# Values and gates of tiles 2 and 3 projected inside their own iterations, fillers reassigned, and the last two row tiles finished from PSUM

**Profile.** How to read it: one execution, slowest core, us unless ns; L and a number is a source line. 1 busy time by engine, 2 the same in 40 slices (tenths; PEclk the granted TensorE clock), 3 DMA queues, 4 the chain that set the end, 5 groups by cost and what they waited for, 6 DMA issues and landing times.

```text
span 830.3 us, 12685 instructions; the slowest of 8 cores (826.0 to 830.3 us)
## 1 busy us (share of the span) xinstructions
PE 767.1 (92%) x4232; PEld 380.1 (46%) x4232; DVE 438.6 (53%) x745; ACT 222.9 (27%) x392; POOL 275.3 (33%) x302
## 2 busy tenths in 40 slices
PE   0098989999999999999999999999999999999993
PEld 0033445544554555545544444444444444444661
DVE  0137354675787765475489833212124422278866
ACT  1111353436334465514431100111110011122321
POOL 2012244755655543111044300121210024344755
PEclk9999998999999999999999999999999999999997
DMA  8999989550202552355366500242421026434212
GB/s 149 197 177 217 175 243 197 122 137 5 76 21 77 137 119 77 82 120 124 57 144 154 134 1 0 77 99 54 99 55 25 1 77 151 78 77 127 93 74 113
DMA packets 19934, 85.96 MB, mean 104 GB/s; under 512 B 2464, under 2 KB 2720, under 8 KB 17056
## 3 DMA queue, kind: packets, MB, share of 16 engines
q0 software_dynamic: 8496, 43.52, 29.9%
q1 hardware_dynamic: 11376, 41.64, 14.7%
HBM read 116.08 MB, written 8.39 MB: 150 GB/s over the span
## 4 chain that ended last, share of the span: by engine, by line
PE 82%; DMA 9%; issue 3%; DVE 2%; POOL 2%; ACT 1%; DVEq 0%; POOLq 0%; ACTq 0%
PE ps L624 37%; PE ps L651 18%; PE ps L382 8%; PE ps L438 6%; PE ps L373 6%; DMA arena<-ada_w_l 6%; DMA arena<-x_l 4%; PE ps L390 2%; PE ps L445 2%; PE ps L507 1%; PE ps L481 1%; POOL arena L1238 1%; PE ps L547 0%; PE ps L549 0%; PE ps L533 0%
## 5 line engine op out<-in xcount | busy, mean ns | idle before, releaser
L624 PE MATMUL ps<-arena 128*128 128x512 bf16 (+1 forms) x1520 | 308.7, 363 | 0.0
L624 PEld LDWEIGHTS ps<-arena 128*128 128x128 bf16 x1520 | 148.6, 98 | 155.7 <-issue 1.7
L651 PE MATMUL ps<-arena 128*128 128x512 bf16 x704 | 154.6, 379 | 0.9 <-DVE arena L1066 0.9
L1066 DVE TENSOR_TENSOR arena<-ps,arena 128x512 bf16<-128x512 f32 (+1 forms) x95 | 61.8, 651 | 165.0 <-PE ps L624 149.8
L813 ACT ACTIVATE arena<-ps 128x512 f32<-128x512 f32 (+1 forms) x95 | 53.3, 564 | 308.3 <-PE ps L624 308.2
L651 PEld LDWEIGHTS ps<-arena 128*128 128x128 bf16 x704 | 68.8, 98 | 82.7 <-issue 1.2
L382 PE MATMUL ps<-arena 128*128 128x512 bf16 x384 | 86.8, 379 | 0.1
L373 PE MATMUL ps<-arena 128*128 128x512 bf16 x352 | 83.5, 386 | 3.2 <-ACT arena L705 2.3
L1328 POOL TENSOR_TENSOR arena<-arena 128x1024 bf16<-128x1024 f32 x22 | 52.5, 2388 | 102.1 <-PE ps L651 101.6
L1264 POOL DMA_DIRECT2D arena<-w_gu_l x37 | 21.6, 586 | 170.3 <-PE ps L624 165.0
L1112 DVE TENSOR_TENSOR arena<-ps,arena 128x512 f32<-128x512 f32 x62 | 42.2, 689 | 36.1 <-PE ps L651 35.9
(11 more groups left out here) (92 smaller groups left out, 737.4 us busy)
## 6 DMA issues: line engine op xcount, KB each, us to landing
arena<-w_gu_l POOLq DMA_DIRECT2D x37, 512.0 KB, 5.4
arena<-ada_w_l POOLq DMA_DIRECT2D x12, 1024.0 KB, 11.7
arena<-w_down SPq DMA_DIRECT2D x22, 512.0 KB, 3.7
arena<-x SPq DMA_DIRECT2D x16, 512.0 KB, 3.7
out<-arena SPq DMA_DIRECT2D x15, 512.0 KB, 2.7
arena<-w_in_l POOLq DMA_DIRECT2D x6, 1024.0 KB, 46.9
arena<-x_l POOLq DMA_DIRECT2D x2, 2048.0 KB, 26.2
arena<-x_l SPq DMA_DIRECT2D x2, 2048.0 KB, 17.0
```

The costliest lines, as they stand in the source:

```text
L624: ins = e.matmul(ps[pb + gu][:, 0:ncol], lhsT=wgu[w][:, gu, kc, :], rhs=h2T[b][:, kc, cs], start=(kc == 0), stop=(kc == 7))
L651: ins = e.matmul(ps[pb + half], lhsT=aT[:, tb, fi, t * 128:(t + 1) * 128], rhs=wd_s[:, fi, half * 512:(half + 1) * 512], start=(fi == 0), ...
L1066: e.tensor_tensor(out=aT[:, b, fi, cs], in0=ps[2 * (k % 2) + 1][:, 0:ncol], in1=sgate[k % 4][:, 0:ncol], op=ALU.mult).then_inc(s["dve_a"], 1)
```

**Starting point.**

| what | value |
|---|---|
| time, median of 3 runs (range) | 830.91 us (830.83 to 831.59) |
| profiled execution: its own time | 831.83 us |
| its span on the slowest core (all cores) | 830.3 us (826.0 to 830.3) |
| TensorE busy, share of the span | 767.1 us, 92% |
| VectorE, GpSimd, ScalarE busy | 438.6, 275.3, 222.9 us |
| TensorE's share of the chain that ended last | 82% |
| loads of an x part by the sync queue: size, median from issue to landing | 2048 KB, 17.0 us |
| loads of an adaLN weight block: size written, median from issue to landing | 1024 KB, 11.7 us |

**Computes.**

```python
mod = silu(c) @ ada_w + ada_b                      # shift, scale, gate, twice
h = x * (1 + scale_m) + shift_m
z = h @ w_in                                       # cg, xin, bg, q, k, v, g: 512 columns each
u = cg * xin
y_conv = bg * (w0 * u[t-2] + w1 * u[t-1] + w2 * u[t])
q, k = rotary(q), rotary(k) * 128 ** -0.5
r = head_groupnorm(retention(q, k, v))             # chunks of 128 rows, one state per head
mix = concat([y_conv, silu(g) * r]) @ w_out
x = layernorm(2 ** 0.25 * x + gate_m * mix)
h = x * (1 + scale_f) + shift_f
ff = (silu(h @ w_gate) * (h @ w_up)) @ w_down
x = layernorm(2 ** 0.25 * x + gate_f * ff)
```

**Change tried.** Before, v and g of all four first tiles are projected ahead of and inside iteration 1. After, only tiles 0 and 1 are; those of tiles 2 and 3 go through the general pair projection in iterations 2 and 3. The fillers move with them: the modulation of x block 2 goes from iterations 2 and 3 to iteration 4, the convolution groups of blocks 1 and 2 and the adaLN blocks to other iterations, with other banks for two of them. ScalarE normalises the heads of tile n - 1 within iteration n in all iterations (before, those of the first tiles at the beginning of the next one). Loads of the second gate row and of the third rotary table move from the start of the sync queue's order to its sixth iteration. At the end, tile 14 is added, measured and centred in PSUM as tile 15 was already, and GpSimd adds the bias of tile 14 after the rstd of tile 15 and not before it.

```diff
     F[0][0] = conv(4)
-    c = conv(5)
-    F[1] = [[], [], [c[0]], [c[1]] + ada(0) + [c[2]]]
-    for n in (2, 3):
-        c = conv(4 + n)
-        F[n] = [[c[0]] + x(2, 4 * n - 8, 4 * n - 7), ada(n - 1) + x(2, 4 * n - 7, 4 * n - 5), [c[1]] + x(2, 4 * n - 5, 4 * n - 4), [c[2]]]
-    c = conv(8) + conv(9) + conv(10) + conv(11)
-    F[4] = [[c[0]], [], [c[1]] + ada(3), []]
-    F[5] = [[c[2]], [], [c[3]] + ada(4), [c[4]]]
-    F[6] = [[c[5]], [], [c[6]] + ada(5), []]
-    F[7] = [[c[7]], [], [c[8]] + ada(6), [c[9]]]
-    F[8] = [[c[10]] + x(3, 0, 2), x(3, 2, 4), [c[11]] + ada(7), [("c1", 12)]]
-    F[8][2] = [c[11]] + x(3, 4, 8) + ada(7)
+    c = conv(5) + conv(6) + conv(7)
+    F[1] = [[c[0]], [c[1]], [c[2]], ada(0)]
+    F[2] = [[c[3]], [], [c[4]], ada(1)]
+    F[3] = [[c[5]], [], [c[6]], []]
+    F[4] = [[c[7]] + x(2, 0, 2), x(2, 2, 4), ada(2) + x(2, 4, 8), [c[8]]]
+    for n in (5, 6, 7):
+        c = conv(3 + n)
+        F[n] = [[c[0]], [], [c[1]] + ada(n - 2), [c[2]]]
+    c = conv(11)
+    F[8] = [[c[0]] + x(3, 0, 2), ada(6) + x(3, 2, 4), [c[1]] + x(3, 4, 8) + ada(7), [c[2], ("c1", 12)]]
     F[9] = [[("c2", 12)], [("c1", 13)], [("c3", 12)], [("c2", 13)]]
...
-    B = {("c1", 4): 0}
-    B.update({("ada", j): j + 1 for j in range(3)})
+    B = {("c1", 4): 0, ("ada", 0): 3, ("ada", 1): 0}
     B.update({("h2", g): (2, 3, 2, 3, 0, 1, 2, 3)[g] for g in range(8)})
...
                     e.wait_ge(s["dve_rb"], 4)
-                if it in (("ada", 0), ("ada", 1), ("ada", 2)):
-                    e.wait_ge(s["act_sg"], it[1] + 2)
+                if it == ("ada", 0):
+                    e.wait_ge(s["dve_rb"], 8)
+                if it == ("ada", 1):
+                    e.wait_ge(s["act_sg"], 1)
                 if it == ("h2", 0):
...
-            def first_gate(lo, hi):
-                e.wait_ge(d_win[6], 16)
-                for t in range(lo, hi):
-                    e.wait_ge(s["dve_rb"], 4 + t + 1)
-                    proj_first(t, 3, t).then_inc(s["pe_vg"], 1)
             for it in FILL[0][0]:
...
                     e.wait_ge(s["act_cs"], 5)
-                else:
-                    e.wait_ge(s["dve_yc"], t + 1)
+                e.wait_ge(s["dve_yc"], t + 1)
                 proj_first(t, 1, t).then_inc(s["pe_qk"], 1)
             e.wait_ge(d_win[5], 16)
-            for t in range(4):
-                if t < 2:
-                    e.wait_ge(s["dve_rb"], t + 2)
-                if t == 2:
-                    e.wait_ge(s["dve_yc"], 5)
-                proj_first(t, 2, (5, 6, 7, 4)[t]).then_inc(s["pe_vg"], 1)
+            for t in range(2):
+                e.wait_ge(s["dve_rb"], t + 2)
+                proj_first(t, 2, 5 + t).then_inc(s["pe_vg"], 1)
...
                 transpose_qk(n - 1)
-                if n == 1:
-                    first_gate(0, 2)
                 for it in before_S:
...
                 state(n - 1)
-                if n == 1:
-                    first_gate(2, 4)
                 for it in before_qk:
...
                     if n == 4:
-                        e.wait_ge(s["act_sg"], 4)
-                        e.wait_ge(s["dve_ada"], 3)
+                        e.wait_ge(s["act_sg"], 2)
+                        e.wait_ge(s["dve_ada"], 2)
                     proj_tok(n, 0, s["pe_qk"])
...
                 retention(n - 1)
-                if n == 1:
-                    e.wait_ge(s["act_v"], 4)
                 for it in before_vg:
                     fill(it)
-                if n >= 4:
+                if n == 1:
+                    e.wait_ge(d_win[6], 16)
+                    for t in range(2):
+                        e.wait_ge(s["dve_rb"], 4 + t + 1)
+                        proj_first(t, 3, t).then_inc(s["pe_vg"], 1)
+                if n >= 2:
                     e.wait_ge(s["act_sg"], n)
+                    if n == 2:
+                        e.wait_ge(s["dve_rb"], 8)
+                        e.wait_ge(s["dve_ada"], 1)
                     if n == NT - 1:
...
                 fill(it)
-            for t in range(4):
+            for t in range(2):
                 e.wait_ge(s["pe_vg"], t + 1)
-                v_evac(t, (5, 6, 7, 4)[t])
+                v_evac(t, 5 + t)
...
                 qk_evac(n - 1)
-                if n in (2, 3, 4):
-                    norm_heads(n - 2)
                 if 13 <= n < 15:
                     x1_norm(2 * n - 26)
-                if n == 1:
-                    for t in range(4):
-                        e.wait_ge(s["pe_vg"], 4 + t + 1)
-                        e.activation(out=sg_t[t], in_=ps[t], func=AF.Silu).then_inc(s["act_sg"], 1)
                 for it in before_S + before_qk:
...
                     fill(it)
-                if n >= 4:
-                    norm_heads(n - 1)
+                norm_heads(n - 1)
+                if n == 1:
+                    for t in range(2):
+                        e.wait_ge(s["pe_vg"], 3 + t)
+                        e.activation(out=sg_t[t], in_=ps[t], func=AF.Silu).then_inc(s["act_sg"], 1)
+                if n >= 2:
                     e.wait_ge(s["pe_vg"], 2 * n + 1)
...
             def x2_norm(n):
-                e.wait_ge(s["dve_lng2"], n + 1)
+                e.wait_ge(s["dve_lng2"], n + 1 if n < NT - 2 else NT)
                 e.wait_ge(s["pl_rstd2"], n + 1)
...
-            rotate(0, 0, 4)
-            rotate(1, 1, 5)
+            for t in range(2):
+                rotate(t, t, 4 + t)
             for dc in range(4, 8):
                 h_mod(1, dc)
-            rotate(2, 2, 6)
-            rotate(3, 3, 7)
+            for t in range(2, 4):
+                rotate(t, t, 4 + t)
...
-            def last_add(half):
-                n, pb = NT - 1, pair(("dn", 2, NT - 1))
+            def last_add(n, half):
+                pb = pair(("dn", 2, n))
                 hs = slice(half * 512, (half + 1) * 512)
...
-            def last_stats():
-                n, pb = NT - 1, pair(("dn", 2, NT - 1))
+            def last_stats(n):
+                pb = pair(("dn", 2, n))
                 B = l2[n % 2]
...
-            def last_center(half):
-                n, pb = NT - 1, pair(("dn", 2, NT - 1))
+            def last_center(n, half):
+                pb = pair(("dn", 2, n))
                 hs = slice(half * 512, (half + 1) * 512)
                 e.wait_ge(s["dve_mv2"], n + 1)
-                e.scalar_tensor_tensor(out=ps[pb + half], in0=ps[pb + half], scalar=l2[n % 2]["mv"][:, 0:1], in1=lng[:, hs],
+                e.wait_ge(d_out[n % 4], 16 * (n // 4))
+                to = xn3[n % 4][:, hs] if n < NT - 1 else ps[pb + half]
+                e.scalar_tensor_tensor(out=to, in0=ps[pb + half], scalar=l2[n % 2]["mv"][:, 0:1], in1=lng[:, hs],
                                        op0=ALU.subtract, op1=ALU.mult).then_inc(s["dve_lng2"], 1)
...
                 e.wait_ge(s["pl_rstd2"], n + 1)
-                e.wait_ge(s["dve_lng2"], n + half + 1)
-                e.wait_ge(d_out[n % 4], 16 * (n // 4))
+                e.wait_ge(s["dve_lng2"], NT + half + 1)
                 e.scalar_tensor_tensor(out=xn3[n % 4][:, hs], in0=ps[pb + half], scalar=l2[n % 2]["rstd"][:, 0:1], in1=lnb[:, hs],
...
                     down_add(p[1], p[2], pair(p))
-                elif p[0] == "dn" and p[2] < NT - 1:
+                elif p[0] == "dn" and p[2] < NT - 2:
                     down_add(2, p[2], pair(p))
...
                     centre = None
-            last_add(0)
-            last_add(1)
-            last_stats()
-            last_center(0)
-            last_center(1)
+            for n in (NT - 2, NT - 1):
+                last_add(n, 0)
+                last_add(n, 1)
+                last_stats(n)
+                last_center(n, 0)
+                last_center(n, 1)
             last_finish(0)
...
                 e.wait_ge(s["act_rn"], 4 * n + 4)
+                e.wait_ge(s["act_sg"], n + 1)
                 e.wait_ge(s["pe_try"], n)
...
                 gate_mul(n - 1)
-                if n < 7:
-                    e.wait_ge(s["pe_ada"], 4 + n)
-                    ada_load(adal[(n + 1) % 2], d_ada[(n + 1) % 2], ADA_LATER[n + 1])
+                if n in (1, 2, 4, 5, 6, 7):
+                    j = n + 1 if n < 3 else n
+                    e.wait_ge(s["pe_ada"], 4 + j - 1)
+                    ada_load(adal[j % 2], d_ada[j % 2], ADA_LATER[j])
                 if n == 8:
...
                     n = p[2]
-                    if n == NT - 1:
+                    if n == NT - 2:
                         affine_x2(n - 1)
                     rstd_row(n, l2[n % 2], s["dve_mv2"], s["pl_ve2"], s["pl_rstd2"], s["act_x2"])
-                    if 1 <= n < NT - 1:
+                    if 1 <= n and n != NT - 2:
                         affine_x2(n - 1)
...
             x_load(2)
-            e.dma_start(out=G_f, in_=adabg_d[1:2, :].partition_broadcast(128)[:, 0, :]).then_inc(s["d_gate1"], 16)
-            e.wait_ge(s["dve_rb"], 8)
```

(5 more changed lines are left out.)

**After the run.** The edit cost 1.2% of the run time.

The changed kernel is slower: the ratio to the kernel before is 1.0125 (95% interval 1.0101 to 1.015), some 10 us; the profiled execution took 840.9 us, the kernel before 831.07 us (median). Only runs in which no die ran at a lowered clock are compared; in three of the five runs of the changed kernel one or both did, which puts the plain median of the first four at 865.46 us.

What follows compares the result with a forecast made beforehand. TensorE was taken to bound the kernel, so only its gaps could be won. Sum: 830.9 - 7 (gaps and slow matmuls) + 3 (w_out wait) - 0.5 (end) = 826.4 us; predicted 826.5 us, between 821.5 and 831.5.

Steps and rivals of the forecast that it cites:

- this wait: In iteration 5, GpSimd waits for the second w_out piece queued behind the fourth x part, standing 8 to 14 us.
- behind the matmuls of iteration 5: TensorE's work in iteration 5 was to cover GpSimd's stand, so that some 3 us of it reach TensorE.
- The 17.0 us taken for the x part: Sync queue: time for the load of an x part to land, by the table; issue expected at about 133 us.
- strongest way to a slower kernel: Iteration 5: all 8 us of the w_out wait reach TensorE, slower clock adds 2 us, 833 us; slower given 0.15.
- The gain of 7 us: From 97 to 150 us: most of the 7.8 us in TensorE's gaps and slow matmuls won by the reordering, say 7.
- The wait of 2.88 us for the adaLN weights: Longest TensorE gap between 97 and 150 us, for the third adaLN block, to be read an iteration later.
- The slow matmuls: Two conv groups behind the adaLN wait: 5.77 us against 3.62 us for the same sixteen matmuls; 2.1 us counted as winnable.
- head norms done in their own iteration: Heads normalised in the iteration that made them, so the next state product should not wait; part of the 7 us.
- The end: After the last matmuls: one GpSimd bias addition moves behind the last rstd, its store meets the last ones; 0.5 us gained.

**Why the prediction was wrong.**

Forecast was a gain of 4.5 us, to 826.5 us; the kernel became 1.25% slower.

**The main cause.** The load of the fourth part of x (2 MB) stood directly ahead of the second piece of w_out (0.5 MB) in the sync queue, at the time when GpSimd needed that piece. GpSimd stood for 14.00 us and TensorE for 8.84 us, and the matmuls behind took 2.3 us more than an iteration earlier. Two runs show it from both sides: with the x part moved behind the w_out pieces and all else of the change kept, the kernel took 832.42 us, 0.9985 of the kernel before on the same chip; with that order of loads forced on the kernel before and nothing else changed, it took 843.66 us, 1.0116 of it. In the kernel before, the two loads were issued 11.5 us apart and the piece arrived at 150.37 us, 0.84 us after GpSimd was ready for it: there was no slack left. The change advanced the need for the piece by 6.6 us and set back the load ahead of it by 9.7 us, and the piece arrived 6.6 us later; 0.84 + 6.6 + 6.6 make the 14.0 us. The sync engine issues its loads in program order, so the piece, whose buffer was free at 131.44 us, went out only at 139.21 us, when the x part could go.

**The wait was foreseen, its price mis-sized.** The prediction named this wait, with GpSimd standing for 8 to 14 us (measured 14.00) from a load near 133 us (measured 138.79), and let only 3 us of it reach TensorE, "behind the matmuls of iteration 5". It was 8.84 us, and 11.2 us with the slow matmuls. The step that failed is the comparison of the landing with TensorE's remaining matmuls. TensorE had 14.6 us of them from the start of iteration 5 (141.44 to 156.05 us). GpSimd came to the fold 1.5 us after that start, and between the landing and TensorE's next need it had the fold (the gate row multiplied into the w_out piece), the state scaling, the head rstd and two sums to do: from 156.98 to 164.63 us, 7.7 us. So, as an estimate from these times, what exceeds 14.6 - 1.5 - 7.7 = 5.4 us of the stand reaches TensorE whole: the predicted 8 to 14 us were worth 2.6 to 8.6 us, and the sum held only the low end. The length of the queue behind a late transfer belongs to the sum.

That the stand itself came out inside its range is in part luck. The load went out 5.8 us later than counted, and iteration 5 began about as much later (141.44 instead of near 135 us). The 17.0 us taken for the x part is the median of two unlike loads, 11.1 and 22.8 us; the x part landed after 10.9 us, and the piece another 7.1 us behind it, a term that the prediction did not have. In most of these 7.1 us an adaLN block of 1 MB was also on its way in GpSimd's queue (142.34 to 156.5 us); its share was not tried apart.

**The clock came on top.** After standing from about 156 to 164.89 us, TensorE's eight-matmul group took 3.62 us against 1.89 us before the wait, and the granted clock was 0.51 over those 5 us, the lower level of 1.2 GHz:

```profile
164.80:169.80 5.00, 4.91 (x24) 2.71 (x25) 0.00 (x0) 1.95 (x4) 3.98 (x3) 0.51 0.46 56
141.40:144.10 2.70, 2.66 (x25) 1.75 (x26) 0.58 (x1) 1.72 (x4) 1.58 (x2) 1.00 0.93 316
```

The second line is the same group of steps one iteration earlier. The Trainium skill, page "TensorE: Matmul & The Clock Gate", Part 1, says that the throttled state is the default and that activity releases it; the trace agrees, with 0.51 behind the stand and 1.00 ahead of it. The prediction had this only in its strongest way to a slower kernel (the whole wait of 8 us and 2 us for the clock, 833 us). That path is the one that came about; it still held the large gain.

**The gain of 7 us was the second error.** It was counted as nearly all of the 7.8 us of idle time and slow matmuls between 97 and 150 us. With the loads in a good order, all the rest of the change together was worth 0.15% (0.06% to 0.24%), 1.3 us. In the changed kernel TensorE's idle time in that stretch fell only from 5.72 to 4.35 us. The wait of 2.88 us for the adaLN weights did go; but in the iterations that are now short of TensorE's work new waits came: 0.93, 0.71, 1.16 and 0.51 us for ScalarE's copy and VectorE's mask. The slow matmuls went from their place, and behind the first new waits, on the slowest core, eight matmuls took 3.36 us instead of 1.89. One other order of the fillers did not help: with the loads in the good order and a convolution group put into the gap between the state products and the transposes of y, the waits there vanished and 2.76 and 2.24 us came up at the next scores, 1.0017 of the kernel before. This fits iterations that are bound by the chain of scores, mask, retention, head norm and copy, which runs over several engines: moving v and g into them made TensorE start each sooner, not the chain shorter. That is argued from the waits and the order of the programs; no run shortened the chain. The waits of 0.7 us at the state products went, as forecast for head norms done in their own iteration, but the copy of q and k now stands behind these norms on ScalarE. A further 1.43 us of idle time stands between 180 and 220 us in the run with the good order, 1.07 us of it for VectorE, where the kernel before had none. Over 97 to 220 us TensorE is then idle for 5.75 us instead of 6.96 on the slowest cores, 1.2 us less, which is of the size of the 1.3 us.

**The end.** Predicted was a gain of 0.5 us; the change of the end alone measured 1.0003 of the kernel before (0.9992 to 1.0014), so no gain shows, and one of this size is just not excluded. The rstd no longer waits for a bias, as read, but the last stores stand behind the store of tile 14, which waits for the bias that was moved.

Together the wait (11.6 us by the runs, counted as 3), the gain (1.3 us in all, counted as 7) and the end (counted as 0.5) make up 14.8 us, nearly all of the distance between 826.4 us and the 841.5 us that the ratio gives.

Not tried apart: the later loads of the gate row and the rotary table, and the modulation in iteration 4. With the x part moved behind the pieces they are part of the 0.15%; in the changed kernel as it stands that modulation also set the time at which the x part, and the piece behind it, could go out.

**What to carry to other kernels.**

When a change moves work in time, list the transfers of each queue in their order and compare, for each, the time of issue, what stands ahead of it, and the new time of need; an arrival that just fitted is a wait in waiting. A load whose own buffer is free can still stand behind what another load of its queue waits for, here for 7.8 us. Price a late transfer by the whole program of the engine that waits for it, up to the point where the bounding engine needs a result, plus the slow clock after the stand. And do not count idle time of the bounding engine as a gain before the chain that causes it is seen to get shorter; here most of it came back at the next waits.

**What the runs showed of the hardware.**

On the slowest core of each run, a 0.5 MB load landed 3.5 us after its issue when it went out alone, and 17.6 and 22.1 us after it when a 2 MB load of the same queue had been issued 0.42 us ahead. In the kernel before it took 9.5 us: the 2 MB load issued 11.5 us ahead had just landed, after 11.1 us, and 1 MB of another queue was on its way. The time differs between the cores of one run: 15.0 to 18.1 us in the changed kernel, 12.4 to 22.1 us in the kernel before with the order forced on it. The Trainium skill, page "DMA: Bandwidth & Descriptors", section "Queues, rings and completion order", says that each DMA engine takes the descriptors of a ring in their order; the traces agree: the small load never overtook the large one, it landed behind it on all eight cores of both runs, and with the order turned round it was no longer waited for.
